# Stick-breaking attention: eight heads taken in pairs, their units in other banks of PSUM

## The edit

Scores of heads 2m and 2m+1 are issued together, alternating between them: the operands of one are on partitions 0 to 63, of the other on 64 to 127, and each head has a bank of its own (z_bank, banks 2 to 5). The products with the values are issued in the same way, into two halves of the partitions of one bank. Units 22 and on use banks 0 and 1, the four small ones banks 6 and 7. The order of the work on TensorE changes with this, and ScalarE takes the last Exp of two heads at once, in even turns.

```diff
--- before.py
+++ after.py
@@ -320,6 +320,21 @@
 
         UP0, OUT0 = N_UNIT, N_UNIT + N_UPS
         N_DENSE = OUT0 + N_OUTS
+
+        PAIR_UNITS = {22: (1, 19), 23: (0, 21), 24: (1, 22), 25: (6, None), 26: (7, None), 27: (0, 23),
+                      28: (6, 25), 29: (7, 26), 30: (1, 24), 31: (0, 27), 32: (1, 30), 33: (0, 31)}
+
+        def unit_bank(u):
+            return PAIR_UNITS[u][0] if u in PAIR_UNITS else u % 3
+
+        def unit_in_bank_ahead(u):
+
+            return PAIR_UNITS[u][1] if u in PAIR_UNITS else u - 3
+
+        def z_bank(h):
+            return 2 + 2 * (h // 2 % 2) + h % 2
 
         def raw_no(n):
 
@@ -641,10 +656,10 @@
                     act.wait_ge(S["cols_ready"], 1)
                     b = {"gate": C_BM, "ga": C_BA, "gx": C_BX}[kind] + c
                     for j in range(2):
-                        ins = nc.scalar.activation(dst[:, c + j, :], bank(u % 3)[:, j * T:(j + 1) * T],
+                        ins = nc.scalar.activation(dst[:, c + j, :], bank(unit_bank(u))[:, j * T:(j + 1) * T],
                                                    ACT.Identity, bias=cols[:, b + j:b + j + 1])
                 else:
-                    ins = nc.scalar.activation(flat(dst[:, c:c + 2, :]), bank(u % 3), ACT.Copy,
+                    ins = nc.scalar.activation(flat(dst[:, c:c + 2, :]), bank(unit_bank(u)), ACT.Copy,
                                                scale=SB_D ** -0.5 if kind == "sq" else 1.0)
                 step(ins, "unit_read")
                 if n is not None:
@@ -741,15 +756,17 @@
 
             lrf, lif = flat(lr), flat(li)
-            for k in range(SB_H + 2):
+            for k in range(SB_H + 3):
                 if k < SB_H:
                     act.wait_ge(S["z_psum"], k + 1)
-                    step(nc.scalar.activation(zs[:, k, :], bank(3 + k % 3)[:, 0:T + P], ACT.Abs))
+                    step(nc.scalar.activation(zs[:, k, :], bank(z_bank(k))[:, 0:T + P], ACT.Abs))
                     step(nc.scalar.activation(zs[:, k, :], zs[:, k, :], ACT.Exp, scale=-1.0))
                     step(nc.scalar.activation(zs[:, k, :], zs[:, k, :], ACT.Ln, bias=1.0), "z_log")
-                if k >= 2:
-                    act.wait_ge(S["r_min"], k - 1)
-                    step(nc.scalar.activation(att[:, k - 2, :], att[:, k - 2, :], ACT.Exp), "att_ready")
+
+                for h in (k - 3, k - 2) if k % 2 == 0 else ():
+                    if 0 <= h < SB_H:
+                        act.wait_ge(S["r_min"], h + 1)
+                        step(nc.scalar.activation(att[:, h, :], att[:, h, :], ACT.Exp), "att_ready")
                 if k < SB_H:
                     for u in TURN_UNITS[k]:
                         read_unit(u)
@@ -939,12 +956,13 @@
 
                 kind, _, c, n = unit(u)
-                if u >= 3 and 0 in parts:
-                    if u - 3 < CONV_UNITS:
-                        pe.wait_ge(S["conv_done"], u - 2)
+                if u >= 3 and 0 in parts and unit_in_bank_ahead(u) is not None:
+                    left = unit_in_bank_ahead(u) + 1
+                    if left <= CONV_UNITS:
+                        pe.wait_ge(S["conv_done"], left)
                     else:
-                        pe.wait_ge(S["unit_read"], u - 2 - CONV_UNITS)
-                dst = [bank(u % 3)[:, j * T:(j + 1) * T] for j in range(2)]
+                        pe.wait_ge(S["unit_read"], left - CONV_UNITS)
+                dst = [bank(unit_bank(u))[:, j * T:(j + 1) * T] for j in range(2)]
                 if n is None:
                     pe.wait_ge(S["xc_ready"], 4)
                     pe.wait_ge(S["bd_in"], 16 * 4)
@@ -1126,38 +1144,60 @@
                 lo_products(UP0 + i, ub, up_cols, 4, y_hi[n], range(4)).then_inc(S["up_psum"], 1)
 
-            for k in range(SB_H + 2):
-                if k < SB_H:
-                    if k >= 3:
-                        pe.wait_ge(S["r_min"], k - 2)
-                    o = SB_D * (k % 2)
-                    kt, qt = raw["sk"][o:o + SB_D, k // 2, :], raw["sq"][o:o + SB_D, k // 2, :]
-                    zb = bank(3 + k % 3)
-                    mm(zb[:, 0:T], kt[:, 0:P], qt, start=True, stop=True, skip_group_check=True)
-                    mm(zb[:, T:T + P], kt[:, P:T], qt[:, P:T], start=False, stop=True,
+            def scores(m):
+
+                if m == 0:
+                    pe.wait_ge(S["unit_read"], 21 - CONV_UNITS)
+                if m >= 2:
+                    pe.wait_ge(S["r_min"], 2 * m - 2)
+                pair = (2 * m, 2 * m + 1)
+                kt, qt = ([raw[n][SB_D * a:SB_D * a + SB_D, m, :] for a in range(2)] for n in ("sk", "sq"))
+                for a, h in enumerate(pair):
+                    mm(bank(z_bank(h))[:, 0:T], kt[a][:, 0:P], qt[a], start=True, stop=True,
+                       skip_group_check=True)
+                for a, h in enumerate(pair):
+                    mm(bank(z_bank(h))[:, T:T + P], kt[a][:, P:T], qt[a][:, P:T], start=False, stop=True,
                        skip_group_check=True).then_inc(S["z_psum"], 1)
-                    for u in TURN_UNITS[k]:
-                        run_unit(u)
-                if 1 <= k <= SB_H:
-                    h = k - 1
-                    pe.wait_ge(S["z_masked"], h + 1)
-                    zb = bank(3 + h % 3)
-                    mm(zb[:, 0:T + P], negtri[:], zs[:, h, :], start=False, stop=True,
+
+            def remainders(h):
+                pe.wait_ge(S["z_masked"], h + 1)
+                zb = bank(z_bank(h))
+                mm(zb[:, 0:T + P], negtri[:], zs[:, h, :], start=False, stop=True, skip_group_check=True)
+                mm(zb[:, P:T], negones[:], zs[:, h, T:T + P], start=False, stop=True,
+                   skip_group_check=True).then_inc(S["r_psum"], 1)
+
+            def rows_of_pair(m):
+
+                pe.wait_ge(S["att_ready"], 2 * m + 2)
+                yb = [ps[SB_D * a:SB_D * a + SB_D, 6 + m // 2, m % 2 * T:m % 2 * T + T] for a in range(2)]
+                pair = tuple(enumerate((2 * m, 2 * m + 1)))
+                for a, h in pair:
+                    mm(yb[a], vS[:, 0, h * SB_D:(h + 1) * SB_D], att[:, h, 0:T], start=True, stop=False,
                        skip_group_check=True)
-                    mm(zb[:, P:T], negones[:], zs[:, h, T:T + P], start=False, stop=True,
-                       skip_group_check=True).then_inc(S["r_psum"], 1)
-                if k == SB_H:
-                    up_product_dense(0)
-                if k >= 2:
-                    h = k - 2
-                    pe.wait_ge(S["att_ready"], h + 1)
-                    o = SB_D * (h % 2)
-                    yb = ps[o:o + SB_D, 6 + h // 4, (h // 2 % 2) * T:(h // 2 % 2 + 1) * T]
-                    mm(yb, vS[:, 0, h * SB_D:(h + 1) * SB_D], att[:, h, 0:T], start=True, stop=False,
-                       skip_group_check=True)
-                    last = mm(yb[:, P:T], vS[:, 1, h * SB_D:(h + 1) * SB_D], att[:, h, T:T + P],
+                for a, h in pair:
+                    last = mm(yb[a][:, P:T], vS[:, 1, h * SB_D:(h + 1) * SB_D], att[:, h, T:T + P],
                               start=False, stop=True, skip_group_check=True)
-            last.then_inc(S["yb_psum"], 1)
+                return last
+
+            for m in range(SB_H // 2):
+                scores(m)
+                if m:
+                    remainders(2 * m - 2)
+                for u in TURN_UNITS[2 * m]:
+                    run_unit(u)
+                if m >= 2:
+                    if m == 2:
+                        pe.wait_ge(S["unit_read"], 30 - CONV_UNITS)
+                    rows_of_pair(m - 2)
+                if m:
+                    remainders(2 * m - 1)
+                for u in TURN_UNITS[2 * m + 1]:
+                    run_unit(u)
+            remainders(SB_H - 2)
+            remainders(SB_H - 1)
+            rows_of_pair(2)
+            up_product_dense(0)
+            rows_of_pair(3).then_inc(S["yb_psum"], 1)
 
             for i in range(1, N_UPS):
@@ -1514,12 +1554,12 @@
                 if k >= 2:
                     h = k - 2
                     dve.wait_ge(S["r_psum"], h + 1)
-                    step(stt(att[:, h, :], bank(3 + h % 3)[:, 0:T + P], 0.0, flat(past_bias[:]),
+                    step(stt(att[:, h, :], bank(z_bank(h))[:, 0:T + P], 0.0, flat(past_bias[:]),
                              ALU.min, ALU.add), "r_min")
                 if k < SB_H:
 
                     dve.wait_ge(S["z_log"], k + 1)
-                    step(stt(zs[:, k, :], bank(3 + k % 3)[:, 0:T + P], 0.0, zs[:, k, :],
+                    step(stt(zs[:, k, :], bank(z_bank(k))[:, 0:T + P], 0.0, zs[:, k, :],
                              ALU.max, ALU.add))
 
                     diag = zs[:, k, :].rearrange("p (a t) -> p a t", t=P)[:, 0:3:2, :]
```

## The computation

```python
z = jnp.einsum('bhqd,bhkd->bhqk', q_blk, kt).astype(jnp.float32) * Dh ** -0.5
q_pos = blk * SB_BLOCK + jnp.arange(SB_BLOCK)
past = key_pos[None, :] < q_pos[:, None]
log_stay = jnp.where(past, jax.nn.log_sigmoid(-z), 0.0)
log_after = lax.cumsum(log_stay, axis=3, reverse=True) - log_stay
att = jnp.where(past, jnp.exp(jax.nn.log_sigmoid(z) + log_after), 0.0)
return jnp.einsum('bhqk,bhkd->bhqd', att.astype(vt.dtype), vt)
```

## Where the time went without the edit

| what | value |
|---|---|
| median of 3 executions | 570.83 us |
| the profiled execution, its own time | 572.3 us |
| its span in the profile | 570.6 us |
| attention stage: first score to the last product with the values | 190.9 to 269.0 us |
| TensorE busy from 190.90 to 268.40 us (77.50 us) | 76.02 us |
| VectorE, ScalarE, GpSimd busy in the same stretch | 43.24, 54.63, 51.40 us |
| granted clock of TensorE in the same stretch | 1.00 |
| one dense unit on TensorE, in the chain | 4.02 + 1.92 us |
| two small units on TensorE, in the chain | 1.73 us |
| from 268.40 us to the end: DMA engines busy, bytes moved | 0.89, 365 GB/s |

### Profiler output for the unedited kernel

How to read it: one execution, slowest core, us unless ns; L and a number is a source line. 1 busy time by engine, 2 the same in 40 slices (tenths; PEclk the granted TensorE clock), 3 DMA queues, 4 the chain that set the end, 5 groups by cost and what they waited for, 6 DMA issues and landing times.

```text
span 570.6 us, 8426 instructions
## 1 busy us (share of the span) xinstructions
PE 530.6 (93%) x3441; PEld 392.5 (69%) x3441; DVE 241.8 (42%) x373; ACT 218.8 (38%) x267; POOL 220.3 (39%) x191
## 2 busy tenths in 40 slices
PE   8999999999999999999987947999999999999891
PEld 8998889999998988988986845334443543344230
DVE  3799336532211993344898477111220202021106
ACT  4352884332554647689863152011110201020102
POOL 8586796745336874647799400000000000000000
PEclk9999999999999999999998987999999999999997
DMA  9855544342332444243789469999999999999981
GB/s 290 235 166 154 152 145 115 107 148 76 103 120 74 156 146 141 76 148 101 269 336 422 200 249 368 401 425 420 419 423 419 422 421 421 423 420 422 422 332 74
DMA packets 55596, 147.79 MB, mean 259 GB/s; under 512 B 6285, under 2 KB 37126, under 8 KB 43270
## 3 DMA queue, kind: packets, MB, share of 16 engines
q1 hardware_dynamic: 53984, 145.88, 67.2%
q0 software_dynamic: 288, 1.05, 0.5%
q10 hardware_dynamic: 1286, 0.32, 0.3%
HBM read 146.19 MB, written 1.05 MB: 258 GB/s over the span
## 4 chain that ended last, share of the span: by engine, by line
PE 67%; DVE 9%; DMA 5%; issue 2%; ACT 2%; DVEq 0%; ACTq 0%
PE ps L1245 25%; PE ps L907 13%; PE ps L918 7%; DMA ring<-in_moe_w_dram 5%; PE ps L1230 3%; PE ps L1194 3%; PE ps L873 3%; PE ps L1270 2%; PE ps L1054 2%; PE ps L1047 2%; PE ps L1202 1%; DVE dn L1551 1%; PE ps L1136 1%; DVE qk L1531 1%; PE ps L1145 1%
## 5 line engine op out<-in xcount | busy, mean ns | idle before, releaser
L560 POOL TENSOR_TENSOR w_lo<-ring,w_hi 128x512 fp32r<-128x512 f32 x136 | 183.7, 1383 | 96.3 <-ACT w_hi L593 95.9
L907 PE MATMUL ps<-xh,w_hi 128*128 128x256 f32 x464 | 116.3, 290 | 2.0 <-DVE vc L1361 1.0
L907 PE MATMUL ps<-xl,w_hi 128*128 128x256 f32 x464 | 112.7, 283 | 0.0
L907 PEld LDWEIGHTS ps<-xh,w_hi 128*128 128x128 f32 x464 | 88.6, 191 | 3.9 <-DVE vc L1361 1.2
L907 PEld LDWEIGHTS ps<-xl,w_hi 128*128 128x128 f32 x464 | 88.8, 191 | 0.5 <-issue 0.5
L1245 PE MATMUL ps<-ring,qk 128*64 128x512 f32 x328 | 80.9, 594 | 2.0 <-DMA ring<-in_moe_w_dram 2.0
L593 ACT ACTIVATE w_hi<-ring 128x2048 fp32r<-128x2048 f32 x35 | 67.0, 1914 | 22.3 <-PE ps L918 15.0
L918 PE MATMUL ps<-xh,w_lo 128*128 128x256 f32 x480 | 64.6, 285 | 0.0
L918 PEld LDWEIGHTS ps<-xh,w_lo 128*128 128x128 f32 x480 | 60.2, 191 | 0.5 <-POOL w_lo L560 0.2
L1245 PEld LDWEIGHTS ps<-ring,qk 128*64 128x64 f32 x328 | 26.1, 137 | 46.6 <-issue 46.2
L1722 DVE TENSOR_TENSOR yT<-yT,ps 128x512 f32<-128x512 f32 x8 | 5.5, 688 | 102.8 <-PE ps L1245 102.8
(11 more groups left out here) (333 smaller groups left out, 903.6 us busy)
## 6 DMA issues: line engine op xcount, KB each, us to landing
ring<-in_moe_w_dram SPq DMA_DIRECT2D x61, 1024.0 KB, 20.2
dn<-in_moe_w_dram SPq DMA_DIRECT2D x20, 1024.0 KB, 22.6
ring<-in_w_in_dram SPq DMA_DIRECT2D x17, 1024.0 KB, 5.8
ring<-in_w_merge_dram SPq DMA_DIRECT2D x12, 1024.0 KB, 5.3
tmp<-in_moe_w_dram SPq DMA_DIRECT2D x10, 1024.0 KB, 21.1
xin<-in_moe_w_dram SPq DMA_DIRECT2D x5, 1024.0 KB, 25.2
ring<-in_w_out_dram SPq DMA_DIRECT2D x4, 1024.0 KB, 8.8
ring<-in_w_up_dn_dram SPq DMA_DIRECT2D x2, 1024.0 KB, 5.1
```

Of the source, the lines that this page charges most:

```text
L560: last = nc.gpsimd.tensor_tensor(lo_place(n)[:, part], raw_unit(n)[:, part], hi_place(n)[:, part].bitcast(F32), ALU.subtract)
L907: mm(dst[j], wh[:, k, o:o + P], rhs[:, k, :], start=(k == 0 and rhs is x_hi and j % 2 == 0), stop=False, skip_group_check=True)
```

## Expected

TensorE's work was taken to bound most of the attention stage, with ScalarE and VectorE setting the pace after unit 31. Of about 5 us saved, 0.8 us reached the path: 570.83 - 0.8 = 570.0 us, between 568.2 and 571.6.

## Timing with the edit

Run time stayed within half a per cent, up by 0.34%.

The changed kernel is slower: a median of 574.07 us in 22 executions (572.32 to 577.32) against 572.15 us for the kernel before in 22 executions beside it (570.57 to 572.98), ratio 1.0034, 95% interval 1.0023 to 1.0045. The profiled execution took 574.49 us (span 572.8 us), against 572.3 us (span 570.6 us) before.

The account below looks back on a forecast made before the run.

Parts of the forecast that it names:

- The alternating halves overlap, at some 1.0 us a pair: Attention matmuls on TensorE: a pair of heads takes 1.0 us instead of 1.7 (scores) and 1.6 (values), about 5 us in all.
- What is saved before 213 us only lengthens the wait for the convolution: Attention stage before 213 us: TensorE's savings there only lengthen its wait for the RG-LRU convolution on VectorE.
- From there to the end of unit 31 some 2 to 3 us are saved: After the convolution wait: two score pairs, one pair of values and the reordering save some 2 to 3 us.
- After unit 31 ScalarE and VectorE set the pace, TensorE is idle about 4 us: End of attention: the turns of ScalarE and VectorE set the pace; TensorE idles about 4 us before the last values.
- The first up-projection ends at 267.4 us: First up-projection on TensorE, behind the attention values: it ends at 267.4 instead of 268.12 us.
- Everything behind shifts with that chain: Behind the up-projection: ScalarE's split, the merge and the experts' loads all come 0.8 us earlier.
- The rival named for the slower side: 64-partition scores don't overlap, paired Exp delays unit reads: last values about 1 us later, 572.0 us; slower by over 0.2%: 0.14.

## Review

### Why the prediction was wrong

It forecast 570.0 us, 0.8 us faster than before; the kernel became 0.34% slower (574.07 against 572.15 us). Of the 4.1 us between forecast and measurement 1.3 us lie in the base: the forecast started from three executions of the kernel before with a median of 570.83 us, and its 22 executions beside the changed kernel have 572.15 us. The rest is the change itself, 1.9 us slower instead of 0.8 us faster.

**The main cause of the measured outcome is TensorE's clock.** The change makes TensorE finish its attention work earlier, it then waits longer for VectorE, and behind these waits its granted clock falls to 0.50 (1.2 instead of 2.4 GHz) for several microseconds. After a wait of 2.73 us near the end of the stage, the first up-projection took 7.79 us, and two heads' values 1.55 us. With only this wait filled by 11 small matmuls whose results are unread, the clock stayed at 1.00, the same work took 5.88 and 0.87 us, and the stage, from the first scores to the copy of the attention's result, 78.29 us instead of 80.91; before the change it was 79.21. With the wait at 211 us filled as well, by 9 more, the kernel ran at 0.9956 times the kernel before (0.9942 to 0.9970) instead of 1.0034. The Trainium skill describes, in "TensorE: Matmul & The Clock Gate", Part 1, a gate that lets TensorE's clock through in full or in half, set by how busy the engine has lately been. The traces agree: apart from the stretches in which it changes, the granted clock is 1.00 or 0.50 around these waits, and it stays at 1.00 where unread matmuls stand in them.

Point by point:

- *The alternating halves overlap, at some 1.0 us a pair.* Right in kind and better than said: a pair takes 0.85 us for the scores and 0.80 us for the values, the time of one head before. The Trainium skill says in "TensorEngine Tiling (Array Packing)", Tiling Modes, that different tiles can run in parallel; the rows agree for both forms used here.
- *What is saved before 213 us only lengthens the wait for the convolution.* Right: 1.16 us became 2.16. Missed was that a longer wait has a price of its own. Five traces had this wait: three kept the clock behind it and two lost it. The run that lost it, with both waits at the end filled, needed 79.96 us from the first scores to the copy of the attention's result; the run that kept it, with the first of them filled, 78.29 us, which puts that loss at about 1.7 us.
- *From there to the end of unit 31 some 2 to 3 us are saved.* Somewhat more: TensorE took 25.63 us from the end of the wait to the end of unit 31 (213.55 to 239.18), where it took 29.06 us (213.33 to 242.39), so 3.4 us.
- *After unit 31 ScalarE and VectorE set the pace, TensorE is idle about 4 us.* Right: 2.73 + 1.52 = 4.25 us ahead of the values of heads 4 and 5.
- *The first up-projection ends at 267.4 us.* This is the step that failed. It took the 5.7 us of the kernel before for work that now stood behind an idle TensorE, and put the cost of a lower clock at nothing; the up-projection took 7.79 us and ended near 270.0 us. With the first wait filled it ended at 267.46 us and the stage was 2.62 us shorter (78.29 against 80.91 us).
- *Everything behind shifts with that chain.* Right, with the other sign: the copy started 1.95 us later, the last instruction 2.20 us later.
- *The rival named for the slower side was scores that don't overlap and a late paired Exp.* The first half did not happen. The second half is a part of the loss: with one Exp a turn again the ratio was 0.9994, though the clock still fell in the traced execution. With the up-projection moved ahead of the values of heads 4 and 5, so that real work stood in the wait for the Exp, it was 0.9948 (0.9928 to 0.9968), the fastest form measured. Its traced execution, in which the clock fell too, took 570.71 us; the median is 568.35 us, and most executions had a higher mean clock than the traced one.

Without the clock's loss the stage was 0.86 us shorter than before (78.35 against 79.21 us), which is the 0.8 us of the forecast. The medians of that run and of the kernel before beside it lie 2.5 us apart (569.67 and 572.21 us). The traces show where the rest can come from. Behind the stage, from the copy to the start of the last instruction, the eight traced executions need either about 296.2 us or about 295.0 us, and both forms occur with the old kernel and with the changed one. The kernel before took 572.3 us with 296.17 us, and 571.05 us with 295.17 us when only its wait of 1.16 us was filled, which left its stage as it was (79.25 us). The filled run's trace, the slowest of its five executions, has the long form and took 571.26 us, about 1 us less than the kernel before in the same form. So 0.9956 probably holds some luck in which form its five executions had; like with like, the gain is nearer 0.9 us. What decides between the two forms stays open, and with it whether the change has a part in it.

### What to carry to other kernels

When a change makes TensorE faster inside a stage, list the waits that its free time turns into, and read the granted clock behind each: the work that stands after a wait is to be priced at both levels of the clock. Place real work there, as the up-projection ahead of the values did, before thinking of filler; where nothing fits, matmuls with unread results can pay. Before a gain is read from a few executions, compare a stage between two fixed points of the traces: here the rest of the kernel alone varies by over 1 us. And look where the traced execution stands among the others of its kernel. Pairing matmuls of half the array's rows or columns is worth a whole head of each pair here, but only in a stage that TensorE ends.

### What the runs showed of the hardware

- Two float32 matmuls on partitions 0 to 63 and 64 to 127, into different banks, take the time of one (0.63 + 0.22 us for both shapes), and so do two into different halves of one bank's partitions (0.58 + 0.22 us), even in a group of only four.
- Behind idle times of 2.71 to 2.73 us the granted clock fell in all three traces that had one; two of the three are the second slowest of twelve executions, so it may not fall every time. It fell in two of five traces behind 2.16 us. It did not fall behind 1.16 us, nor behind 1.5 us where the first gap was filled. The wait of 2.16 us thus costs 0 or about 1.7 us.
- The times of the changed kernel go with the mean granted clock of the whole execution: 572.32 to 572.70 us in the four executions at 0.974 or 0.975, 574.13 to 574.50 us in the six at 0.968, 575.14 to 577.32 us in the five at 0.966 or less. So the clock, lost in more or fewer places, is the likely source of their spread over 5 us.
- The fall comes late: at 258 to 260 us the mean was still 0.93, though TensorE had been idle from 255.3 to 258.0 us. It is the work after the wait that is slow, not the stretch that shows little work.
- At a granted clock of 1.00 the same work took about 0.2 us more behind matmuls on halves of the array, such as scores and values, than behind matmuls on all of it: 0.84 against 0.65 us for the first matmul of a head's remainders, and 4.02 against 3.83 us for the first 32 recorded matmuls of a unit. So 0.2 us of the 7.79 against 5.68 us of the first up-projection is its new place behind the values and not the clock: with the clock at 1.00 it took 5.88 us there.
